# A first expert's rows gathered the other way round, and the two best experts found over all pairs

**Profiler page.** The page is one execution under the profiler, slowest core; times in us unless marked ns, Lnnn a source line. Parts: engine busy times, 40 slices in busy tenths (PEclk is TensorE's granted clock), DMA queues, the critical chain, the costliest instruction groups (busy, mean ns, idle before and its releaser), DMA issues. The chain is left out here.

```text
span 1231.3 us, 17277 instructions
## 1 busy us (share of the span) xinstructions
PE 1193.1 (97%) x7182; PEld 631.1 (51%) x7182; DVE 317.7 (26%) x550; ACT 261.0 (21%) x443; POOL 22.9 (2%) x48
## 2 busy tenths in 40 slices
PE   9999999998998999999999999999999989999996
PEld 6977888886887443334334333334333323433332
DVE  6786554546684110000010001101001000100102
ACT  6566444335563001000100001010000001001101
POOL 3000000001200000000000000000000000000000
PEclk9989999998999999999999999999999989999999
DMA  9429555624657699999999999999999999999994
GB/s 337 164 68 320 194 172 201 238 75 136 216 206 306 285 423 423 419 413 420 423 422 419 415 419 424 424 419 424 417 416 421 420 425 418 425 418 415 422 423 192
DMA packets 94540, 419.07 MB, mean 340 GB/s; under 512 B 11936, under 2 KB 39344, under 8 KB 71936
## 3 DMA queue, kind: packets, MB, share of 16 engines
q1 hardware_dynamic: 92288, 412.51, 83.4%
q0 software_dynamic: 1888, 5.41, 1.4%
q10 hardware_dynamic: 288, 0.07, 0.0%
HBM read 416.92 MB, written 1.05 MB: 339 GB/s over the span
## 5 line engine op out<-in xcount | busy, mean ns | idle before, releaser
L2285 PE MATMUL bank<-ring,xT 128*64 128x384 f32 (+1 forms) x2048 | 401.4, 544 | 0.0
L2285 PEld LDWEIGHTS bank<-ring,xT 128*64 128x64 f32 x2048 | 142.1, 137 | 250.9 <-issue 248.0
L2319 PE MATMUL bank<-ring,aT_main 128*64 128x512 f32 x896 | 197.9, 594 | 2.9 <-DMA ring<-in_w_down_e 2.9
L2319 PEld LDWEIGHTS bank<-ring,aT_main 128*64 128x64 f32 x896 | 62.5, 137 | 128.6 <-issue 122.4
L2278 PE MATMUL bank<-ring,xT 128*32 128x384 f32 (+1 forms) x1024 | 106.0, 547 | 5.5 <-DMA ring<-in_w_gate_e 5.0
L1846 PE MATMUL bank<-hi,eT_hi 128*128 128x512 f32 x176 | 70.4, 400 | 1.7 <-DVE eT_lo L1548 1.7
L1850 PE MATMUL bank<-hi,eT_lo 128*128 128x512 f32 x176 | 68.8, 391 | 0.0
L1849 PE MATMUL bank<-lo,eT_hi 128*128 128x512 f32 x176 | 68.7, 390 | 0.0
L2278 PEld LDWEIGHTS bank<-ring,xT 128*32 128x32 f32 x1024 | 28.9, 109 | 70.1 <-issue 61.4
L1519 DVE TENSOR_TENSOR lo<-raw_pair,hi 128x2048 fp32r<-128x2048 f32 x22 | 50.2, 2291 | 24.7 <-ACT hi L1112 24.7
L2309 PE MATMUL bank<-ring,aT_extra 128*32 128x256 f32 x896 | 51.7, 381 | 0.0
(11 more groups left out here) (251 smaller groups left out, 1286.4 us busy)
## 6 DMA issues: line engine op xcount, KB each, us to landing
ring<-in_w_down_e SPq DMA_DIRECT2D x40, 2048.0 KB, 26.7
ring<-in_w_gate_e SPq DMA_DIRECT2D x64, 1024.0 KB, 23.1
ring<-in_w_up_e SPq DMA_DIRECT2D x64, 1024.0 KB, 21.9
ring<-in_w_gate_e SPq DMA_DIRECT2D x64, 768.0 KB, 23.1
ring<-in_w_up_e SPq DMA_DIRECT2D x64, 768.0 KB, 27.3
ring<-in_w_down_e SPq DMA_DIRECT2D x32, 1024.0 KB, 23.3
raw_pair<-in_w_gate_d SPq DMA_DIRECT2D x11, 1024.0 KB, 5.3
raw_pair<-in_w_up_d SPq DMA_DIRECT2D x11, 1024.0 KB, 7.8
```

The lines of the kernel that those rows point to most:

```text
L2285: last = mm(main[s][j * MAIN:(j + 1) * MAIN, 0:w], xt[:, k, 0:MAIN], piece[:, (2 * j + s) * w:(2 * j + s + 1) * w], start=(k == 0), stop=( ...
L2319: last = mm(D_MAIN[j * MAIN:(j + 1) * MAIN, :], aT_main[:, a:a + MAIN], piece[:, (k % 2) * D + j * BK:(k % 2) * D + (j + 1) * BK], start=( ...
```

**Starting point.**

| | before |
|---|---|
| median of 3 runs | 1231.77 us |
| profiled execution, its own time | 1233.44 us |
| its span in the profile | 1231.3 us |
| TensorE (PE) busy | 1193.1 us, 97% |
| VectorE (DVE) busy | 317.7 us, 26% |
| ScalarE (ACT) busy | 261.0 us, 21% |
| HBM read | 416.92 MB |
| weight traffic, 600 to 1200 us | 420 GB/s, share of the DMA engines 1.01 |

**Task.**

```python
logits = jnp.einsum('bsd,de->bse', h, w_router).astype(jnp.float32)
top_val, top_idx = lax.top_k(logits, TOP_K)          # TOP_K = 2, 8 experts
gates = jax.nn.softmax(top_val, axis=-1)
combine = jnp.sum(jax.nn.one_hot(top_idx, 8) * gates[..., None], axis=-2)
for e in range(8):
    # swiglu: (silu(h @ w_gate) * (h @ w_up)) @ w_down, widths 1024 -> 3584 -> 1024
    out = out + combine[..., e:e + 1] * swiglu(h, w_gate[e], w_up[e], w_down[e])
```

**Modification.** The choice of the two best experts compares all pairs of an expert's logits: an expert is chosen if fewer than two others beat it. The one-hot matrices and the gap for the gates are worked out later (`two_best`). For expert 0, the picks are now the stationary operand and x the moving one, so that the gathered rows come out as rows by channels; VectorE copies out one half and ScalarE the other, TensorE transposes each half, and VectorE scales them into `xT`. The first gate projection starts on the first half of the channels. `turns`, which writes the order of the experts, is split: its first part stands right behind the picks and ahead of the copy of the rows, its second part (`turn_columns`) behind the gates.

```diff
--- before.py
+++ after.py
@@ -336,7 +336,7 @@
     lg, eq, key, oh1, oh2, lg2 = (per_expert() for _ in range(6))
     GATE_AT = cut[0]
     gate, marks, rank = (per_expert() for _ in range(3))
-    chosen = lg
+    chosen = lg2
     gcol = small[:, col(KD):cut[0]]
     psc = small[:, col(2):cut[0]]
     m1, m2, kk, gap, e2, g1, g2 = (small[:, col(TT):cut[0]] for _ in range(7))
@@ -387,6 +387,7 @@
     tr_full, aT_part, aT_ready = S("tr_full"), S("aT_part"), S("aT_ready")
     pick_ready, pick_gated_ready = S("pick_ready"), S("pick_gated_ready")
     gathered, pgT_full, pgT_ready = S("gathered"), S("pgT_full"), S("pgT_ready")
+    rows_full, rows_ready, xT_half = S("rows_full"), S("rows_ready"), S("xT_half")
     xT_ready, gcol_loaded = S("xT_ready"), S("gcol_loaded")
     weights_loaded = [S(f"weights_loaded{i}") for i in range(LOAD_SEMS)]
     weights_used = [S(f"weights_used{j}") for j in range(2)]
@@ -1182,6 +1183,9 @@
                     junction(1, "o", t)
                     wait_full(act, 1, f"fT{t}0")
                     drain(copy(hT_route[:, 0:4, t * P:(t + 1) * P], bank_k(1, f"fT{t}0")), 1, f"fT{t}0")
+                act.wait_ge(rows_full, 2)
+                act.wait_ge(rows_ready, 1)
+                copy(y[0][0:CAP, BK:2 * BK], U_MAIN[1][0:CAP, :]).then_inc(rows_ready, 1)
                 act.wait_ge(gap_ready, 1)
                 activation(e2, gap, ACT.Exp).then_inc(e2_ready, 1)
 
@@ -1577,6 +1581,12 @@
                     unit(DCH - 1, t, 0, more=False)
                 low_aT(DU - 1, 1)
 
+            def rows_of_8(a):
+                return a.unsqueeze(1).broadcast_to([P, EXPERTS, EXPERTS])
+
+            def columns_of_8(a):
+                return a.unsqueeze(2).broadcast_to([P, EXPERTS, EXPERTS])
+
             def over_e(a):
                 return a.unsqueeze(2).broadcast_to([P, TT, EXPERTS])
 
@@ -1587,7 +1597,7 @@
                     drain(V_.tensor_copy(hT_route[:, 4:8, t * P:(t + 1) * P], bank_k(1, f"fT{t}1")), 1, f"fT{t}1")
                     link(inverse((1, "o"), "x", t))
 
-                revb = rev.unsqueeze(1).broadcast_to([P, TT, EXPERTS])
+                link(V_.tensor_tensor(by_turn[:, :, :], columns_of_8(turn_no), rows_of_8(turn_no), ALU.is_gt))
                 wait_full(dve, 1, "logits")
                 for t in range(TT):
                     ins = V_.tensor_scalar(lg[:, t, :], jb(1, "logits")[:, t * EXPERTS:(t + 1) * EXPERTS], rs["x", t], None,
@@ -1595,19 +1605,20 @@
                 drain(ins, 1, "logits")
                 wait_drained(dve, 1, "logits")
 
-                def top(src, m, oh):
-
-                    link(V_.tensor_reduce(m, src, AX.X, ALU.max))
-                    link(V_.tensor_tensor(eq, src, over_e(m), ALU.is_equal))
-                    link(V_.tensor_tensor(key, eq, revb, ALU.mult))
-                    link(V_.tensor_reduce(kk, key, AX.X, ALU.max))
-                    link(V_.tensor_tensor(oh, key, over_e(kk), ALU.is_equal))
-
-                top(lg, m1, oh1)
-                link(V_.scalar_tensor_tensor(lg2, oh1, NEG, lg, ALU.mult, ALU.add))
-                top(lg2, m2, oh2)
-                V_.tensor_tensor(chosen, oh1, oh2, ALU.add).then_inc(chosen_ready, 1)
-                V_.tensor_tensor(gap, m2, m1, ALU.subtract).then_inc(gap_ready, 1)
+                for t in range(TT):
+                    V_.tensor_tensor(products[:, t, :, :], rows_of_8(lg[:, t, :]), columns_of_8(lg[:, t, :]), ALU.is_gt)
+                    last = V_.tensor_tensor(products[:, TT + t, :, :], rows_of_8(lg[:, t, :]), columns_of_8(lg[:, t, :]), ALU.is_equal)
+                link(last)
+                for t in range(TT):
+                    last = V_.tensor_tensor(products[:, TT + t, :, :], products[:, TT + t, :, :], by_turn[:, :, :], ALU.mult)
+                link(last)
+                link(V_.tensor_tensor(products[:, 0:TT, :, :].rearrange("p t e f -> p (t e f)"),
+                                      products[:, 0:TT, :, :].rearrange("p t e f -> p (t e f)"),
+                                      products[:, TT:2 * TT, :, :].rearrange("p t e f -> p (t e f)"), ALU.add))
+                link(V_.tensor_reduce(eq.rearrange("p t e -> p (t e)"), products[:, 0:TT, :, :].rearrange("p t e f -> p (t e) f"),
+                                      AX.X, ALU.add))
+                V_.tensor_scalar(chosen.rearrange("p t e -> p (t e)"), eq.rearrange("p t e -> p (t e)"), 1.5, None, ALU.is_lt)\
+                    .then_inc(chosen_ready, 1)
                 dve.wait_ge(chosen_ready, 1)
                 for t in range(TT):
                     last = V_.tensor_scalar(marks[:, t, :], chosen[:, t, :], rs["x", t], None, ALU.mult)
@@ -1618,6 +1629,23 @@
                 drain(V_.tensor_copy(count, rk[:, TT * EXPERTS:(TT + 1) * EXPERTS]), 1, "ranks")
                 wait_drained(dve, 1, "ranks")
 
+            def two_best():
+
+                revb = rev.unsqueeze(1).broadcast_to([P, TT, EXPERTS])
+
+                def top(src, m, oh):
+
+                    link(V_.tensor_reduce(m, src, AX.X, ALU.max))
+                    link(V_.tensor_tensor(eq, src, over_e(m), ALU.is_equal))
+                    link(V_.tensor_tensor(key, eq, revb, ALU.mult))
+                    link(V_.tensor_reduce(kk, key, AX.X, ALU.max))
+                    link(V_.tensor_tensor(oh, key, over_e(kk), ALU.is_equal))
+
+                top(lg, m1, oh1)
+                link(V_.scalar_tensor_tensor(lg2, oh1, NEG, lg, ALU.mult, ALU.add))
+                top(lg2, m2, oh2)
+                V_.tensor_tensor(gap, m2, m1, ALU.subtract).then_inc(gap_ready, 1)
+
             def gates():
 
                 dve.wait_ge(e2_ready, 1)
@@ -1630,23 +1658,20 @@
 
             def turns():
 
-                def rows(a):
-                    return a.unsqueeze(1).broadcast_to([P, EXPERTS, EXPERTS])
-
-                def columns(a):
-                    return a.unsqueeze(2).broadcast_to([P, EXPERTS, EXPERTS])
-
                 link(V_.scalar_tensor_tensor(key_no, count, float(EXPERTS), tie, ALU.mult, ALU.add))
-                link(V_.tensor_tensor(by_pair[:, :, :], rows(key_no), columns(key_no), ALU.is_gt))
+                link(V_.tensor_tensor(by_pair[:, :, :], rows_of_8(key_no), columns_of_8(key_no), ALU.is_gt))
                 link(V_.tensor_reduce(turn, by_pair[:, :, :], AX.X, ALU.add))
-                link(V_.tensor_tensor(by_turn[:, :, :], rows(turn), columns(turn_no), ALU.is_equal))
-                link(V_.tensor_tensor(by_pair[:, :, :], by_turn[:, :, :], rows(rev), ALU.mult))
+                link(V_.tensor_tensor(by_turn[:, :, :], rows_of_8(turn), columns_of_8(turn_no), ALU.is_equal))
+                link(V_.tensor_tensor(by_pair[:, :, :], by_turn[:, :, :], rows_of_8(rev), ALU.mult))
                 link(V_.tensor_reduce(order, by_pair[:, :, :], AX.X, ALU.add))
                 link(V_.tensor_scalar(order, order, -1.0, float(EXPERTS), ALU.mult, ALU.add))
                 V_.tensor_copy(order_int, order).then_inc(order_ready, 1)
+
+            def turn_columns():
+
                 columns6 = small[:, GATE_AT:GATE_AT + 3 * TT * EXPERTS].rearrange("p (a e) -> p a e", e=EXPERTS)
                 for a in range(3 * TT):
-                    last = V_.tensor_tensor(products[:, a, :, :], by_turn[:, :, :], rows(columns6[:, a, :]), ALU.mult)
+                    last = V_.tensor_tensor(products[:, a, :, :], by_turn[:, :, :], rows_of_8(columns6[:, a, :]), ALU.mult)
                 link(last)
                 link(V_.tensor_reduce(turned_columns[:, :, :].rearrange("p a r -> p (a r)"),
                                       products[:, :, :, :].rearrange("p a r e -> p (a r) e"), AX.X, ALU.add))
@@ -1685,6 +1710,17 @@
                         gains = gcol[:, k:k + count].unsqueeze(2).broadcast_to([P, count, slots(x)])
                         last = V_.tensor_tensor(xt_of(x)[:, k:k + count, 0:slots(x)], part, gains, ALU.mult)
                 last.then_inc(xT_ready, 1)
+
+            def first_rows():
+                dve.wait_ge(rows_full, 1)
+                V_.tensor_copy(y[0][0:CAP, 0:BK], U_MAIN[0][0:CAP, :]).then_inc(rows_ready, 1)
+
+            def first_turned_rows():
+                dve.wait_ge(gcol_loaded, 16)
+                for n, (of, signal) in enumerate(((U_EXTRA, xT_half), (D_EXTRA, xT_ready))):
+                    dve.wait_ge(gathered, 1 + 2 * n)
+                    V_.tensor_tensor(xT[0][:, 4 * n:4 * n + 4, :], of[:, 0:4 * CAP].rearrange("p (k n) -> p k n", k=4),
+                                     gcol[:, 4 * n:4 * n + 4].unsqueeze(2).broadcast_to([P, 4, CAP]), ALU.mult).then_inc(signal, 1)
 
             def gate_up_product(x, c):
                 w = CHUNKS[c] // 4
@@ -1791,9 +1827,12 @@
             attention(1)
             route()
             picks([0], rank, marks, [0])
+            turns()
+            first_rows()
+            first_turned_rows()
+            two_best()
             gates()
-            turned_rows([0])
-            turns()
+            turn_columns()
```

(42 more changed lines are left out.)

**Forecast.** The weight stream, slightly behind TensorE, was taken to hold the end. The gain was the least of 8.1 (stream), about 7 (usable lead) and 8.4 us, put at 7.3 us: 1231.8 - 7.3 = 1224.5 us, range 1222.8 to 1227.8.

**Effect.** Run time stayed within half a per cent, down by 0.4%.

| | before | after |
|---|---|---|
| median, 19 runs each | 1231.77 us | 1226.14 us |
| lowest to highest | 1229.02 to 1235.07 | 1223.92 to 1232.02 |
| ratio | | 0.996, 95% interval 0.9949 to 0.9972 |
| profiled execution, its own time | 1233.44 us | 1229.98 us |
| its span | 1231.3 us | 1227.8 us |

The change makes the kernel 0.4% faster: 4.9 us by the ratio (0.004 x 1231.77), with 3.4 to 6.3 us by its interval. The profiled pair differs by 3.5 us; why it is less than the median's gain is told further down.

The account below looks back on a forecast made before the run.

Parts of the forecast that it names:

- The cause of the gain: Around the choice and gather: order steps put right behind the picks send the second expert's loads out sooner, by 8.1 us.
- The start of the stream: Second expert's loads: order steps need about 1.9 us from near 397.9, loads out near 400.8 instead of 408.90, 8.1 us sooner.
- The usable lead: Weight stream ahead of TensorE, which frees its slots: some 6.7 us plus TensorE's own gain usable, from 13.6 us landings.
- The waits for weights: First expert's first projection onward: TensorE waits 7.9 us in all, so the stream is slightly behind and holds the end.
- the last wait: TensorE's last wait for weights should nearly vanish with the change.
- TensorE's own way: Choice and gather up to the first projection: projection 0 to 3 us earlier, likelier near 0.5 us.
- The way to a slower kernel: First 10.7 us of projections: copies and transposes keep TensorE at 1.2 GHz, costing 10 us, giving 1234 us; slower 0.02.

Follow-up runs that it names:

- a stream with no gap at all: Changed kernel, load queue not waiting for the order and taking experts by plain numbers, so weights don't match rows: 1227.25 us, ratio 0.9965 to the kernel before.

**Why the prediction was right, and which term of it was off.**

Forecast were 1224.5 us (1222.8 to 1227.8), a gain of 7.3 us; measured were 1226.14 us against 1231.77 us by the medians, and 4.9 us by the ratio. The direction and its cause held; the size of one term didn't.

**The cause of the gain.** The order of the experts is written right behind the picks, so the second expert's loads go out at 401.46 instead of 408.90 us and the weight stream stands still for a shorter part of the gather (156 GB/s from 400 to 405 us instead of 10). That move alone, made in the kernel before with the old gather and the old choice, gave a ratio of 0.9966 (0.9953 to 0.998) against 0.996 for the whole change; the changed kernel with that move undone gave 1.0002 (0.9985 to 1.0019). As far as the timed runs resolve it, the move is needed for any gain and carries nearly all of it.

**The start of the stream: right in kind, 0.7 us too large.** It was forecast 8.1 us sooner and came 7.4 us sooner. Its eight VectorE instructions were to begin near 397.9 us and began at 398.62 us, and the loads forecast for 400.8 us went out at 401.46 us.

**The usable lead: the term that was mis-sized.** The prediction allowed the stream 6.7 us of lead over TensorE, plus what TensorE itself gained: it took the 13.6 us from issue to landing of a 2 MB load of down weights near 482 to 493 us, less 5 us of transfer and 2 us for the start. (By its own terms that is 6.6 us, and 7.1 us with the 0.5 us of TensorE, where it wrote 7.3 us.) The changed kernel's loads of the same weights, issued from 474 to 497 us, land in 9.2 us with the stream already thin around them (14.1 us before, in that window), so 9.2 us and not 7 us is what a landing takes when little is queued ahead. Less 5 us of transfer that leaves 4.2 us; no row shows the 2 us of the prediction. The Trainium skill, page "DMA: Bandwidth & Descriptors", section "Anatomy of one DMA — SWDGE (gpsimd) path", gives 2.0 us fixed and 436 GB/s for one DMA issued from GpSimd; an estimate from it for 2.1 MB is 6.8 us. These loads are issued from SyncE, with others in flight; their trace shows 2.4 us more, and the measurement decides. In whole kernels the lead was worth less still. The kernel before ended 822.4 us after its loads went out, and the kernels with early loads 821.4 us after their first projection; with loads at 408.90 and the projection at 406.20 us that leaves (408.90 + 822.4) - (406.20 + 821.4) = 3.7 us of lead before TensorE binds. Two more rows agree. From 440 to 460 us the changed kernel's stream carried 373 GB/s instead of 421, and from 480 to 500 us 394 instead of 427, which is 3.8 us of its lead of 7.4 us. And with TensorE alone delayed by 2.4 us in the kernel before, which uses up that much of the 3.7 us, the same loads landed in 11.3 us, with the end not moved (ratio 1.0001, 0.9986 to 1.0017). So the forecast gain of 7.3 us should have been near 3.7 us plus TensorE's own, and 4.9 us was measured.

**The waits for weights: right as a sign, wrong as a size.** The prediction took TensorE's 7.9 us of waits for weights as proof that the stream was behind, and as the size of TensorE's slack, and expected the last wait nearly to vanish. The stream is behind, before and after. But in the changed kernel 6.4 us of waits remain, the last of them 1.28 us long (1.25 us before), although its end hangs on the first projection: holding TensorE up by 2.4 us there took the gain away (0.9999, 0.9984 to 1.0014), and a stream with no gap at all brought nothing more (0.9965 against 0.997 for the changed kernel beside it). In eight traces of the two kernels and their variants the end comes 45.1 to 45.4 us behind the last matmul that waited for weights. Where the order is early, that matmul starts 775.9 to 776.7 us after the first projection. The loads that TensorE waits for stand in a stream whose times were set from 440 to 500 us by the places in the ring that TensorE freed, and which ran at 417 to 421 GB/s from 500 to 1200 us. A wait for a DMA is no measure of an engine's slack where that DMA waits for the same engine.

**TensorE's own way: small in the profiled run, larger in others.** The prediction had the first projection 0.5 us sooner as the likeliest, and 0 to 3 us in all. In the profiled pair it was 0.19 us. Counted from the scaling of the logits, it is 12.76 and 12.70 us with the old gather and choice (and 13.09 us where the clock fell earliest), and 13.08, 11.21, 11.21, 11.13 and 10.33 us with the new ones (in the profiled executions of the kernels with the new gather). The 13.08 is the profiled changed kernel, where TensorE ran at 1.2 GHz from 393.4 us, so that its filler matmuls (products that nothing reads, which only keep it busy) ended after the choice was ready, and then for all of the ranks and most of the gather; in the traces with 11 us the clock fell only near the gather. In the one with 10.33 us it was back at full speed ahead of the gather, which took 3.64 us there. So by these traces about 1.5 us of the gain, an estimate, belongs to the gather and the choice in an execution whose clock falls late, and 3.7 + 1.5 = 5.2 us lies beside the measured 4.9 us. The timed runs don't resolve that part: the interval of the moved order alone holds the ratio of the whole change.

**The way to a slower kernel: it didn't happen.** Copies and transposes did not keep the clock down. From 405 to 410 us it was 1.00, and the first 32 projection records took 3.64 us before and after.

**What to carry to other kernels.**

Look for the gap in the busiest stream, and for the small piece of work that the stream waits for: here eight VectorE instructions of 2 us stood behind a gather with which they had nothing to do. Then ask what frees the stream's buffers. A lead is worth only what the buffers hold, and when it is used up the end hangs on the engine that frees them; compare kernels by the distance from each candidate event to the end, which settled here to 0.9 us, with one trace for each kernel (two for the changed one), what medians spread over several us left open. Read the time from issue to landing of loads in the same stage, not the sum of an engine's waits for them, to size such a lead, and take as its floor a landing measured while the stream is thin.

**What the runs showed of the hardware that wasn't expected.**

The place where TensorE's clock falls to the 1.2 GHz level moves between executions of almost the same instructions: in the changed kernel it fell 0.4 us after the logits were scaled in one trace (clock 0.68 from 393 to 394 us) and 4.9 us after it in the other (0.87 from 395 to 396 us), and in the run with no gap the clock was full again before the gather, which then took 3.64 us instead of 5.34 or 6.00 us. The Trainium skill, page "TensorE: Matmul & The Clock Gate", section "What's actually happening", says that the window of activity runs free of the kernel and that the point of change therefore varies; these traces agree in kind. The page gives 0.5 us either way for the point of change after a kernel's first matmul; the two traces here, deep in the kernel, differ by 4.5 us. With it the way from the logits to the first projection varied by 1.9 us for the same kernel (13.08 against 11.21 us).

A hold-up of TensorE early on removed a half-speed stretch 600 us later (granted clock 0.69 to 1.00 from 1000 to 1010 us in the kernel before), and it moved the waits for weights that had come just ahead of it: four of 5.0 us in all became two of 2.7 us. If the one brought the other, which no run here tests by itself, a short delay can seem free for a second reason than slack.
